# A two-layer transformer step on one core: stream 0's last projection units become entries of the hand-written order lists

## The diff under test

`FIRST_UNITS = (7, 6)`: in layer 0 seven units of stream 0 stay ahead of the mixer, in layer 1 six. The rest become tokens `i0` of the PE and ACT lists; the gates, norms of C and log gates of stream 0 become `g0`, `c0`, `l0` (ACT: `g0`).

- Layer 0's opening does the first halves of parts 0 to 3, then the second halves of parts 0 to 2; `i0` x3 are part 3's second half and both halves of part 4.
- Layer 1's ninth modulation step comes after the sixth unit instead of the seventh.
- Group A's first step waits for part 2's copy (`h_ready` 3) instead of part 4's.
- Parts 3 and 4 of layer 1's stream 0 go to banks 6 and 7 instead of 1 and 0; the units of stream 1 wait for their copies.
- The wait for the small inputs moves on DVE from ahead of `norms_A` into it, and on ACT from ahead of the gates to the first step of `C0`.
- The lists are written anew.

```diff
-            for i in range(10 if l else 0):
+            for i in range(FIRST_UNITS[l] if l else 0):
                 in_load(l, 0, i // 2, i % 2)
...
+                elif token == "i0":
+                    in_load(l, 0, (FIRST_UNITS[l] + i) // 2, (FIRST_UNITS[l] + i) % 2)
...
-            return (6 if s else 0) + n % 2 if l else 2 + 4 * s + n % 2
+            if l and s == 0:
+                return (0, 1, 0, 6, 7)[n]
+            return 6 + n % 2
...
                 first_columns(1)
-                units(0, [4])
                 wait("xnT_d", 1)
-                units(1)
+                units(1, range(3))
...
-                    if n >= 2:
-                        wait("h_ready", 10 * l + 5 * s + n - 1)
-                    for half in range(2):
+                    if s == 1:
+                        wait("h_ready", 10 * l + 4 + n)
+                    elif n == 2:
+                        wait("h_ready", 10 * l + 1)
+                    for half in range(start % 2 if n == start // 2 else 0, 2):
...
-                wait("h_ready", 10 * l + 5 * s + 5)
+                wait("h_ready", 10 * l + 5 * s + (5 if s else 3))
```

More of the change, by code:

```diff
@@ L330, in build_program @@
             first_ada_load(i)
-        for n in range(3, 5):
-            in_load(0, 0, n, 0)
-        for n in range(5):
+        in_load(0, 0, 3, 0)
+        for n in range(3):
             in_load(0, 0, n, 1)
@@ L363, in build_program @@
             early_of.append(g_ada)
-            assert at_piece["i1"] == 9 and at_piece["o0"] == 4 and at_piece["a"] % 9 == 8
+            assert FIRST_UNITS[l] + at_piece["i0"] == 9 and at_piece["i1"] == 9 and at_piece["o0"] == 4 and at_piece["a"] % 9 == 8
             assert [at_piece[x] for x in ("A0", "A1", "B0", "B1", "C0", "C1")] == [3, 3, 4, 4, 6, 6]
-            assert [DVE_ORDER[l].count(piece) for piece in ("t0", "t1", "n1", "g1", "l1", "c1", "r0")] == [3, 3, 1, 1, 1, 1, 2]
+            assert [DVE_ORDER[l].count(piece) for piece in ("t0", "t1", "n1", "g1", "l1", "c1", "r0", "g0", "l0", "c0")] \
+                == [3, 3, 1, 1, 1, 1, 2, 1, 1, 1]
             for piece in ("A0", "A1", "B0", "B1", "C0", "C1", "o0", "a"):
@@ L634, in rows_of @@
                     wait("modrow_ready", g)
+                    if g == EARLY:
+                        wait("h_ready", 4)
                 w = weights(first["ada", g, k])
@@ L720, in norm_done, with in_proj @@
                 wait("xnT_d", 4 * l + 2 * j + s + 1)
-            def in_proj(l, s):
+            def in_proj(l, s, start=0):
                 norm_done(l, 0, s)
-                for n in range(5):
+                for n in range(start // 2, 5):
                     c = IN_CUTS[n + 1] - IN_CUTS[n]
-                    if n >= 2:
-                        wait("h_ready", 10 * l + 5 * s + n - 1)
-                    for half in range(2):
+                    if s == 1:
[3 more added lines that the diff above has]
+                    for half in range(start % 2 if n == start // 2 else 0, 2):
                         w = weights(first["in", l, s, n, half])
@@ L950, in out_proj, with mixer @@
                     yield
-            def mixer(l, ada):
-                pieces = {"i1": in_proj(l, 1), "a": ada, "o0": out_proj(l, 0),
+            def mixer(l, ada, in0):
+                pieces = {"i0": in0, "i1": in_proj(l, 1), "a": ada, "o0": out_proj(l, 0),
                           "A0": group_A(l, 0), "B0": group_B(l, 0), "C0": group_C(l, 0),
@@ L1158, in _ @@
                         next(ada)
-                in0, out1 = in_proj(l, 0), out_proj(l, 1)
+                in0, out1 = in_proj(l, 0, 0 if l else FIRST_UNITS[0]), out_proj(l, 1)
                 if l == 0:
                     first_in_proj()
-                for i in range(10 if l else 0):
+                for i in range(FIRST_UNITS[l] if l else 0):
                     next(in0)
@@ L1165, in _ @@
                         norm_T(l, 0, 1)
-                    if l == 1 and i == 6:
-                        next(ada)
-                mixer(l, ada)
+                if l == 1:
+                    next(ada)
+                mixer(l, ada, in0)
                 next(out1)
@@ L1345, in group_C @@
                 b0 = 4 * s
+                if s == 0:
+                    act.wait_ge(small_in[l], 16 * (N_SMALL + l))
                 wait("TC", u + 1)
@@ L1527, in _ @@
                 in0, out1 = in_proj(l, 0), out_proj(l, 1)
-                for i in range(10):
+                for i in range(FIRST_UNITS[l]):
                     next(in0)
@@ L1534, in _ @@
                         next(ada)
-                act.wait_ge(small_in[l], 16 * (N_SMALL + l))
-                gates_B(l, 0)
-                mixer(l, ada)
+                mixer(l, ada, in0)
                 next(out1)
```

45 lines of the change are left out of this document (23 added, 22 removed).

## The computation

```python
mod = silu(cvec) @ ada_w[l] + ada_b[l]               # 1024 -> 6*1024, shift / scale / gate rows
xn = rms_norm(x, norm1_g[l]) * (1 + sc1) + sh1
aq, ak, av, bq, bk, bv, bo, bg, cq, ckv, ckr = split(xn @ w_in[l])      # 1024 -> 2096 columns
oa = windowed / dense attention of rms_norm(aq), rms_norm(ak), av, with a sink per head   # group A
ob = mLSTM in both directions of bq, bk, bv, gates bg, output gate bo                     # group B
oc = latent attention: rms_norm(cq) @ c_wuq, rms_norm(ckv) @ c_wukv, ckr                  # group C
x = x + g1 * (concat(oa, ob, oc) @ w_out[l])
x = x + g2 * (swiglu(...) if l == 0 else top-2-of-8 experts(...))
```

## Baseline

| | us |
|---|---|
| median of 3 runs | 1607.78 (1603.17 to 1608.71) |
| the profiled execution | 1598.65 |
| its span, first to last instruction | 1597.1 |
| PE busy | 1516.1 (95%) |
| DVE / ACT busy | 1164.3 / 917.1 |
| chain that ended last: PE / DVE / ACT / DMA / no wait shown | 83% / 6% / 5% / 3% / 3% |
| mean granted clock of PE | 0.979 of full speed |

### One profiled run, no edit

How to read it: one execution, slowest core, us unless ns; L and a number is a source line. 1 busy time by engine, 2 the same in 40 slices (tenths; PEclk the granted TensorE clock), 3 DMA queues, 4 the chain that set the end, 5 groups by cost and what they waited for, 6 DMA issues and landing times.

```text
span 1597.1 us, 19723 instructions
## 1 busy us (share of the span) xinstructions
PE 1516.1 (95%) x7058; PEld 1163.8 (73%) x7058; DVE 1164.3 (73%) x1222; ACT 917.1 (57%) x791; POOL 70.7 (4%) x113
## 2 busy tenths in 40 slices
PE   6898879999999788999999999999999999999998
PEld 3454447888655556788888888888888888888876
DVE  1364554444536655888888888888888888888998
ACT  1213234344232432777777777777777777777774
POOL 1510000000001000000000000000000000000200
PEclk9999989999999897999999999999999999999999
DMA  9979968865695475999999999999999999999994
GB/s 360 323 205 417 389 223 256 280 211 185 224 322 192 154 286 210 358 377 366 399 374 365 394 378 378 379 381 373 384 378 372 389 376 373 380 381 362 391 403 158
DMA packets 192825, 523.26 MB, mean 328 GB/s; under 512 B 10880, under 2 KB 71456, under 8 KB 187656
## 3 DMA queue, kind: packets, MB, share of 16 engines
q1 hardware_dynamic: 167440, 493.39, 83.3%
q0 software_dynamic: 7024, 18.63, 3.5%
q10 hardware_dynamic: 18312, 10.60, 2.3%
HBM read 505.50 MB, written 17.08 MB: 327 GB/s over the span
## 4 chain that ended last, share of the span: by engine, by line
PE 83%; DVE 6%; ACT 5%; DMA 3%; issue 3%; SPq 0%; DVEq 0%; ACTq 0%
PE PS L617 21%; PE PS L619 21%; PE PS L618 21%; PE PS L732 5%; PE PS L623 4%; DVE parts L2061 3%; PE PS L947 2%; DMA ring<-in_ada_w 2%; PE PS L698 2%; PE PS L637 1%; ACT parts L1454 1%; PE PS L762 1%; PE PS L746 1%; DMA ring<-in_w_in 1%; ACT arena L1291 1%
## 5 line engine op out<-in xcount | busy, mean ns | idle before, releaser
L2061 DVE TENSOR_TENSOR parts<-ring,parts 128x2048 fp32r<-128x2048 f32 x336 | 765.5, 2290 | 103.6 <-ACT parts L1454 100.9
L1454 ACT ACTIVATE parts<-ring 128x2048 fp32r<-128x2048 f32 x336 | 644.2, 1920 | 218.3 <-PE PS L619 218.3
L617 PE MATMUL PS<-parts 128*128 128x512 f32 x1608 | 634.6, 395 | 8.5 <-DVE parts L2061 4.1
L619 PE MATMUL PS<-parts 128*128 128x512 f32 x1608 | 628.1, 391 | 0.0
L618 PE MATMUL PS<-parts 128*128 128x512 f32 x1608 | 627.5, 390 | 0.0
L617 PEld LDWEIGHTS PS<-parts 128*128 128x128 f32 x1608 | 302.6, 188 | 76.5 <-DVE parts L2061 9.3
L619 PEld LDWEIGHTS PS<-parts 128*128 128x128 f32 x1608 | 302.4, 188 | 64.5
L618 PEld LDWEIGHTS PS<-parts 128*128 128x128 f32 x1608 | 302.9, 188 | 61.8 <-issue 0.2
L1614 DVE TENSOR_TENSOR parts<-ring,parts 128x2048 fp32r<-128x2048 f32 x33 | 75.5, 2289 | 53.0 <-PE PS L619 50.2
L732 PE MATMUL PS<-ring,xnT 128*128 128x420 f32 (+1 forms) x240 | 92.2, 536 | 0.0
L1232 ACT ACTIVATE parts<-ring 128x2048 fp32r<-128x2048 f32 x33 | 63.0, 1915 | 29.9 <-PE PS L619 29.9
(11 more groups left out here) (314 smaller groups left out, 935.1 us busy)
## 6 DMA issues: line engine op xcount, KB each, us to landing
ring<-in_moe_w SPq DMA_DIRECT2D x336, 1024.0 KB, 7.0
ring<-in_ada_w SPq DMA_DIRECT2D x40, 1024.0 KB, 7.5
ring<-in_w_in SPq DMA_DIRECT2D x32, 840.0 KB, 10.8
ring<-in_ffn_w SPq DMA_DIRECT2D x44, 512.0 KB, 5.4
ring<-in_w_out SPq DMA_DIRECT2D x16, 1024.0 KB, 8.7
ring<-in_ffn_w SPq DMA_DIRECT2D x11, 1024.0 KB, 4.8
expert_rows<-zeros ACTq DMA_DIRECT2D x17, 512.0 KB, 4.9
ring<-in_ada_w SPq DMA_DIRECT2D x16, 512.0 KB, 11.7
```

Of the source, the lines that this page charges most:

```text
L617: mm(out, s_hi, m_hi, start=start, stop=False)
L619: return mm(out, s_lo, m_hi, start=False, stop=stop)
L1454: A(w_hi(j), slot(n), ACT.Copy).then_inc(hi_ready, 1)
L2061: TT(w_lo(j, 3), slot(W0 + j), w_hi(j).bitcast(f32), ALU.subtract).then_inc(split_done, 1)
```

## On the chip

Run time went up by 0.65%.

| | before | after |
|---|---|---|
| median, same session | 1605.44 (1594.38 to 1615.24) | 1614.2 (1609.15 to 1619.13) |
| ratio after / before | | 1.0065, 95% interval 1.0046 to 1.0084 |
| profiled execution, span | 1598.65, 1597.1 | 1613.7, 1612.1 |
| mean granted clock of PE | 0.979 | 0.969 |

By the ratio the change makes the kernel slower by 0.65%, that is by 10.4 us (7.4 to 13.5); the two medians differ by 8.8. I had forecast 2.75. That 1614.2 lies inside my range of 1602 to 1616 is owed to that range's width, and that it all but meets the 1614.1 of my case "more falls" is luck: that case stood on 6.35 us over a median of 1607.78, and over the 14 runs measured beside the change the kernel before has 1605.44. As a difference the result lies outside what I held likely: I had given "slower by over 0.5%" a chance of 0.05.

A forecast was written before the change was run, and what follows sets the result against it. PE, busy 95% of the span, was taken to bound the kernel; new PE waits of 1.0 + 0.6 + 1.15 = 2.75 us on 1607.78 gave 1610.5 us, range 1602 to 1616.

The forecast's parts named there:

- more falls: Rival: three new holes bring two more clock falls, 2.75 + 3.6 = 6.35 us slower, 1614.1 us; chance 0.17.
- Opening of layer 0: Layer 0's first units: fifth unit 0.3 us later, swallowed by the wait for weights; scores still wait 0.88 for ACT; counted 0.
- (a): Layer 0, ACT: a#9's two transfer starts ahead of C0#6 delay its copy and group C's last product; 1.0 us slower.
- (b): Layer 0, PE: a#18 ahead of B1#5 delays it; wait before C1#1 grows from 0.17 to 0.75; 0.6 us slower.
- Layer 1's start: A0#1 loses its 0.70 us wait, but the scores wait that much longer for ACT's copy behind the gates; gain 0.
- (c): Layer 1, PE: i1#4 moved ahead of A0#4 leaves DVE's scan uncovered before B0#3; 1.15 us slower.
- o0#2 and a#1: Layer 1, PE: two steps change places, sum of work unchanged; 0, within 0.3 us either way.
- The sum: 1.0 + 0.6 + 1.15 = 2.75 us slower; span 1599.9, measured time 1610.5 us.
- My own criterion: Sign of being wrong: a span over 4 us off 1599.9 would make the clock or something unpriced the main term.
- fewer falls: Rival: shifted work in the mixers loses two half-clock falls, -3.6 + 2.75 = -0.85 us, 1606.9 us; chance 0.18.

The follow-up runs named there:

- a_all: The changed kernel with the same unread matmuls in layer 1 that b_all adds to the kernel before; 1600.81 us, ratio to before 0.9982.
- b_all: Kernel before plus unread matmuls in layer 1's stream 1: ahead of group A's product, last norm's transposes, router logits, two group C waits; 1600.4 us, ratio 0.9971.
- d12: Changed kernel with layer 1's i1#4 back between B0#2 and B0#3, plus about 1.16 us of unread matmuls ahead of B0#3's wait; 1612.68 us, ratio to before 1.0065.
- a_warm: Changed kernel plus four unread 128x512 matmuls in layer 1, stream 1, group A, ahead of the product's wait for ACT's exponentials; 1604.14 us, ratio to before 1.0012.
- u_l0: Changed kernel with both layer 0 reorderings undone: a#18 behind B1#5 on PE and DVE, a#9 behind C0#6 on ACT; 1607.67 us, ratio to before 1.0045.
- u_o0: Changed kernel with layer 1's o0#2 behind a#1 again; 1609.12 us, ratio to before 1.004.
- b_i1: Kernel before with one token moved: layer 1's i1#4 on PE ahead of A0#4; 1608.59 us, ratio to before 1.0025.
- u_all: Changed kernel with all four reorderings of old tokens in both layers undone, keeping new tokens, banks and moved waits; 1600.44 us, ratio to before 0.9994.
- u_i1: Changed kernel with only layer 1's i1#4 on PE back between B0#2 and B0#3; 1602.96 us, ratio to before 1.0001.
- d35: Changed kernel with layer 1's i1#4 back, plus about 3.5 us of unread matmuls ahead of B0#3's wait; 1602.72 us, ratio to before 0.9997.

## Review

### Why the prediction was wrong in its size, and what of it held

**Opening of layer 0.** Predicted: the fifth unit 0.3 us later, swallowed by the ring's wait. It came at 45.90 instead of 44.85, 1.05 later, for DVE as said and not for a DMA; the next wait for weights was 1.71 instead of 2.01. Yet the scores came at 69.15 and not at 70.07, as the five units from 50.70 missed a clock fall that those from 49.93 had; the 0.3 is lost in that. The scores wait the same 0.88.

**(a), 1.0.** Held: 1.07, and by the mechanism given. Two started transfers (1.07 us from 132.27) held up ACT's next instruction until 133.38.

**(b), 0.6.** The wait grew by 0.59, as said. The distance from PE's arrival at these steps to C1#1 grew by less, from 4.79 to 5.13, as the steps themselves were 0.25 us shorter in this trace.

Neither term shows in a time of this kernel. Layer 1's norm began on average at 435.9 us in the seven traces with the new order of layer 0 and at 433.9 in the seven with the old one: 2.0 later, on scatters of some 10 us in either group. That is compatible with 1.6 and proves nothing.

**Layer 1's start, 0.** Held: A0#1 without a wait, the scores with 0.87 for ACT. A step that moves ahead on one engine gains nothing while the instruction it depends on stays where it was on another.

**(c), 1.15.** Held as structure: 1.26 in the trace, 1.10 between a_all and b_all.

**o0#2 and a#1, 0 within 0.3.** Not held in the traces, 2.54 of D, again by the length of two stretches of half clock; by the times it can't be told.

**The sum.** This is the step that failed. I added up holes and took the clock behind them as it was, and I gave the case "more falls" a price of two falls at 1.8 us. It was of this kind but of another size: not two falls more but one that lasts 30.7 us instead of 6.8 and takes in the next one of 3.4, and one over the routing that is 3.4 us longer (20.5 instead of 17.1), and so 9 us instead of 3.6. I had looked for falls beside the new hole. The one that mattered lies 40 us behind it, and d12 shows that the hole need not even be idle. My own criterion said that a span more than 4 us off 1599.9 would make the clock or something not priced the main term. It was 12.2 off, and the clock is. But the criterion was a loose one: 4.7 of the 15.0 us between the two spans are only where layer 1 happened to begin, and that scatters by more than 4 us between traces. The range, too, was not built as I said: I named 5.5 us as what widens the cases, and took 4.9 below and 1.9 above.

**The argument by idle time.** Against fewer falls I had cited the Trainium skill (TensorE: Matmul & The Clock Gate, Part 1: The HAM clock gate): idle throttles, activity releases, so new holes would rather bring falls. Two rows speak against reading it so simply. d12 has no idle time before B0#3 and the long stretch all the same. And from 535 to 555 us in the change PE is busy 5.00 of every 5.00 us and stays at 0.50; the clock comes back at 559.9. That a_warm removes the stretch agrees with the rule. The same section of the Trainium skill says that the penalty of the ramp, the climb to full clock, is under 1% of a typical kernel span. These stretches are falls in the middle of a kernel and not that first climb; their 9 us are 0.6% of 1612, small by that measure, and still three times the sum of everything that I had worked out.

What stays open is why the long stretch lasts. The runs show which placements have it (after, u_l0, u_o0, d12, and shorter b_i1) and which don't, and that filling the hole ahead of it removes it. In before, u_all and u_i1 the clock comes back at 100.8 to 101.0 us after the norm, while PE is at the 18 transposes that begin at 97.4; in the changed kernel they begin at 98.55, and it doesn't come back there. What was never tried is other work in their place, such as matmuls of 512 columns, so whether the kind of work behind the hole prolongs the stretch is open. A rule that would have told me this from the kernel before I don't have.

### What to carry to other kernels

When PE sets the end and its granted clock is not 1.00 throughout, a sum of holes is only half a forecast: look at each later place where PE stands for some microseconds and the clock falls, and allow for a shift that turns a short stretch at 1.2 GHz into a long one. To find out, don't compare spans: compare the distance between the same two instructions in both traces, then add a dose of unread matmuls for the idle time, and a second, larger dose. If such a stretch turns up, a few unread matmuls in the idle time ahead of it, short enough to end before what PE waits for, are a cheap cure; their number has to be tried, and so has their worth: in the kernel before, the same four removed a stretch of 6.8 us and brought nothing, as a later one grew.

### What the runs showed of the hardware that I had not expected

- In the traces, one of each kernel, layer 1's clock falls keep their distance from that layer's norm and not from the instructions around them: the first came 56.1 to 56.6 us after it in 13 traces, whether B0#3 stood 1.1 us later or not, and at 59.9 in d35, which has 3.4 us of work inserted ahead of it. before, u_all and u_i1 have the same pattern up to 115 us within 0.2 us, and after, u_l0, u_o0 and d12 share theirs up to the same place and beyond, to 155 us. In layer 0 the falls lay elsewhere in each trace of the same code: behind 100 us at 203.6 in before, at 129.6, 143.3, 150.1, 197.9 and 211.6 in b_i1, whose layer 1 began 7.9 us later. What ties layer 1 to its clock and leaves layer 0 free, I can't say.
- At 0.50 small matmuls pay nearly the full factor: twelve 128x64 records 2.66 us against 1.45, sixteen 8x128 records 3.76 against 2.03.
- The clock can stay at 0.50 for 26 us in which PE is busy without a gap and the DMA engines move next to nothing, a mean of 1 GB/s (533.80 to 559.90 us in the changed kernel).
